# The two row norms ahead of the dilated layer as one expression on GpSimd

**Trace summary.** One profiled execution on the slowest core, in us unless ns is written; L12 is line 12 of the kernel. 1 busy time (PEld: TensorE's weight loads), 2 busy tenths in 40 slices (PEclk: granted clock), 3 DMA queues, 4 the chain that ended last, 5 costly groups with the idle time before them and its releaser, 6 DMA issues.

```text
span 2060.7 us, 26397 instructions
## 1 busy us (share of the span) xinstructions
PE 2013.2 (98%) x9835; PEld 1660.3 (81%) x9850; DVE 1234.6 (60%) x1374; ACT 1021.5 (50%) x1313; POOL 292.0 (14%) x365
## 2 busy tenths in 40 slices
PE   8999989899999999999999999999999999999998
PEld 6888878788888888878788887777778888788887
DVE  5545798865556545898855455555555555445544
ACT  5444675554444445675554445454545444455443
POOL 1000468200000000576200002111100000000000
PEclk9999999999999999999999999999999999999999
DMA  7544554445555555454445554343435554415552
GB/s 268 188 183 181 178 195 158 153 172 191 188 184 196 183 184 190 171 197 157 150 183 195 184 182 144 142 145 142 143 110 199 191 192 155 157 59 214 184 185 100
DMA packets 54626, 354.15 MB, mean 172 GB/s; under 512 B 7696, under 2 KB 8336, under 8 KB 12816
## 3 DMA queue, kind: packets, MB, share of 16 engines
q1 hardware_dynamic: 53968, 352.51, 47.6%
q10 hardware_dynamic: 576, 0.53, 0.1%
HBM read 351.97 MB, written 1.05 MB: 171 GB/s over the span
## 4 chain that ended last, share of the span: by engine, by line
PE 91%; ACT 3%; DVE 2%; POOL 1%; DVEq 1%; issue 1%; POOLq 1%; DMA 0%; SPq 0%; ACTq 0%
PE psum L1924 65%; PE psum L1975 17%; PE psum L2053 2%; PE psum L1990 1%; PE psum L2393 1%; PE psum L2414 1%; DVEq L1347 1%; PE psum L2400 1%; PE psum L1936 1%; PE psum L2254 1%; PE psum L2101 0%; POOL arena L1752 0%; DVE wlo L1090 0%; ACT whi L574 0%; DMA raw<-w_stream 0%
## 5 line engine op out<-in xcount | busy, mean ns | idle before, releaser
L1090 DVE TENSOR_TENSOR wlo<-raw,whi 128x2048 fp32r<-128x2048 f32 x325 | 760.4, 2342 | 400.1 <-ACT whi L574 397.9
L1924 PE MATMUL psum<-whi,xTh 128*128 128x512 f32 (+1 forms) x1936 | 770.8, 398 | 5.8 <-DVE xTl L1107 5.4
L1924 PE MATMUL psum<-whi,xTl 128*128 128x512 f32 (+1 forms) x1936 | 751.9, 388 | 0.0
L1924 PE MATMUL psum<-wlo,xTh 128*128 128x512 f32 (+1 forms) x1936 | 751.8, 388 | 0.0
L574 ACT ACTIVATE whi<-raw 128x2048 fp32r<-128x2048 f32 x325 | 622.1, 1917 | 247.8 <-PE psum L1975 151.2
L1924 PEld LDWEIGHTS psum<-whi,xTh 128*128 128x128 f32 x1936 | 366.5, 189 | 82.2 <-issue 6.4
L1924 PEld LDWEIGHTS psum<-whi,xTl 128*128 128x128 f32 x1936 | 366.1, 189 | 76.2
L1924 PEld LDWEIGHTS psum<-wlo,xTh 128*128 128x128 f32 x1936 | 367.1, 190 | 68.5
L1975 PE MATMUL psum<-whi,braT 128*128 128x512 f32 x1056 | 337.8, 390 | 0.0
L1975 PEld LDWEIGHTS psum<-whi,braT 128*128 128x128 f32 x1056 | 198.2, 188 | 41.2
L1975 PE MATMUL psum<-wlo,braT 128*128 128x512 f32 x528 | 205.6, 389 | 0.0
(11 more groups left out here) (251 smaller groups left out, 1455.0 us busy)
## 6 DMA issues: line engine op xcount, KB each, us to landing
raw<-w_stream SPq DMA_DIRECT2D x326, 1024.0 KB, 4.8
bias<-chunks SPq DMA_DIRECT2D x18, 256.0 KB, 5.2
x<-x_in SPq DMA_DIRECT2D x2, 512.0 KB, 5.0
raw<-w_stream SPq DMA_DIRECT2D x4, 256.0 KB, 7.5
arena<-gate_w SPq DMA_DIRECT2D x2, 512.0 KB, 5.4
arena<-fins SPq DMA_DIRECT2D x2, 512.0 KB, 5.7
con<-consts SPq DMA_DIRECT2D x1, 720.0 KB, 11.0
out<-x ACTq DMA_DIRECT2D x2, 256.0 KB, 2.3
```

What stands on the lines that cost most here:

```text
L1090: TT(wlo[:, r], raw[:, r], whi[:, r].bitcast(F32), ALU.subtract).then_inc(lo_done, 1)
L1924: ins = pe.matmul(dst(rb), s(kt)[:, rows], w[:, r, at_:at_ + cols], start=start and n == 0 and k == 0, stop=stop and n == len(kts) - 1 and ...
```

**Starting point.**

- time, median of three: 2062.32 us
- profiled execution's own time: 2062.44 us
- its span in the trace: 2060.7 us
- PE busy: 2013.2 us, 98%
- DVE busy: 1234.6 us, 60%
- ACT busy: 1021.5 us, 50%
- POOL busy: 292.0 us, 14%
- chain that ended last, PE: 91%
- chain that ended last, POOL: 1%
- mean granted clock of the core: 0.992

**Task.**

```python
def first_block(x, ...):
    ...
    return rms_norm(x, final_norm)

def rmsnorm(x, g):
    xf = x.astype(jnp.float32)
    y = xf * lax.rsqrt(jnp.mean(xf * xf, axis=-1, keepdims=True) + RMS_EPS) * g.astype(jnp.float32)
    return y.astype(x.dtype)

def second_block(x, a_norm, a_w_in, ...):
    h = x
    for i in range(DEPTH):
        ...
            h = h + dilated_mixer(rmsnorm(h, a_norm[j]), a_w_in[j], a_w_out[j])
```

**Change tried.** The factor of the two norms in a row is written as one expression. With A the sum of squares of `x` and B that of `d_x`, before it was 1/sqrt(A/D + eps) times 1/sqrt(B/(A/D + eps)/D + eps). Now it is 1/sqrt((B + eps D (A/D + eps))/D). The parts that need A and the first half of B are computed once these are there, for which ScalarE signals a new semaphore; `double_rms` waits for the last squares after that. A power whose result nothing reads any more stays in the first part.

```diff
@@ program
+        first_ss = sem("squares_but_the_last")
@@ ScalarE, dil
                 act.wait_ge(x_done, b.x + 4)
                 half_squares(1, 0)
                 act.wait_ge(xg_done, 2)
-                half_squares(0, 1)
+                half_squares(0, 1, first_ss)
                 norm_hi(b, 1)
                 act.wait_ge(xg_done, 4)
                 half_squares(1, 1, ss_done)
@@ GpSimd, double_rms
-                wait(ss_done, b.norm * 2 + 2)
-                TT(ss_f, ss8[:, 0:4], ss8[:, 4:8], ALU.add)
+                wait(first_ss, 2)
+                TT(ss_f[:, 0:2], ss8[:, 0:2], ss8[:, 4:6], ALU.add)
                 pool.drain()
                 TS(rs_f, ss_f[:, 0:2], 1.0 / D, EPS, ALU.mult, ALU.add)
                 pool.drain()
+                TS(ss_f[:, 2:4], rs_f, EPS * D, None, ALU.mult)
+                pool.drain()
+                TT(ss_f[:, 2:4], ss_f[:, 2:4], ss8[:, 2:4], ALU.add)
                 TT(rs_f, rs_f, mhalf[:, 0:2], ALU.pow)
                 pool.drain()
-                TT(rs, rs_f, rs_f, ALU.mult)
+                wait(ss_done, b.norm * 2 + 2)
+                TT(ss_f[:, 2:4], ss_f[:, 2:4], ss8[:, 6:8], ALU.add)
                 pool.drain()
-                TT(rs, rs, ss_f[:, 2:4], ALU.mult)
+                TS(rs, ss_f[:, 2:4], 1.0 / D, None, ALU.mult)
                 pool.drain()
-                TS(rs, rs, 1.0 / D, EPS, ALU.mult, ALU.add)
-                pool.drain()
-                TT(rs, rs, mhalf[:, 0:2], ALU.pow)
-                pool.drain()
-                TT(rs, rs, rs_f, ALU.mult).then_inc(r_done, 1)
+                TT(rs, rs, mhalf[:, 0:2], ALU.pow).then_inc(r_done, 1)
```

**Outcome.** Run time stayed within half a per cent, down by 0.35%.

| | before | after |
|---|---|---|
| median, this comparison (6 runs each) | 2061.73 us | 2054.22 us |
| lowest to highest | 2060.07 to 2062.59 | 2052.45 to 2055.93 |
| profiled execution's own time | 2062.44 us | 2054.30 us |
| its span | 2060.7 us | 2052.5 us |

The ratio is 0.9965, with a 95% interval from 0.9955 to 0.9975: the kernel became faster by 7.5 us, 5 to 9 by the interval. The measured time lies 1.4 us under the low end of the predicted range.

A forecast was written before the change was run, and what follows sets the result against it. The prediction took TensorE to bound the kernel where the change acts. Removing 4.56 us of wait and 1.36 us of half clock gives 5.9 us; with some possibly given back at the rotation, it predicted 2056.8 us, between 2055.6 and 2060.0.

The forecast's parts named there:

- the starting point: Time of the kernel before from which the forecast gain was subtracted: 2062.32 us, the median of three runs.
- GpSimd is held by VectorE's `wlo`, not slow by itself: In `double_rms`: two GpSimd operations took 2.31 and 2.04 us beside `wlo`, against 0.2 to 0.7 us undisturbed.
- The chain's last operation, a power, ends 0.4 us before VectorE begins: GpSimd's three operations after the last sum end at 1245.2 us, 0.4 us before VectorE's `wlo`.
- The part of the chain that starts early may lose 0.3 us to a `wlo`: Five GpSimd operations behind `first_ss` (1240.56 us) have 3 us and may lose 0.3 us to `wlo`.
- 4.56 us of wait plus 1.36 us of half clock, 5.9 us: TensorE at `residue_scales`: no wait before the small matmuls, and the next six no longer at about half clock.
- GpSimd's rotation of the scaled rows, which TensorE needs next, may be held by `wlo` a second time, for about 2059 us: Rotation ends about 1256.6 us, just when TensorE wants it; if `wlo` holds its last operation, TensorE waits 2.3 us.
- the prediction's point, 2056.8 us: The single forecast time for the changed kernel, 2056.8 us; faster by over 0.2% was given chance 0.72.
- The clock would fall again behind that wait: Strongest way to slower: rotation's hold doubles, clock falls, 4.6 + 1.4 us, a like wait next unit; 2063 us, slower 0.03.
- The range, 2055.6 to 2060.0 us: Bounds given around the forecast 2056.8 us for the changed kernel's time.
- the allowance for the rotation: Part of the point set aside for a possible TensorE wait of 2.3 us on a held rotation; 0.4 us.

**Why the prediction missed: the mechanism and the local sum held, the starting point and the margin did not.**

The main cause of the measured outcome is that GpSimd's chain for the two norms now ends before VectorE starts its next two `wlo` operations (each makes the low part of a 128x2048 weight slot), so that TensorE does not stand idle for the result. Before, two of the chain's eight operations took 2.31 and 2.04 us because VectorE was making `wlo` beside them, the chain took 7.6 us, TensorE waited 4.6 us for it, and its next matmuls ran at half clock (0.50 granted, the lower of the two levels, 1.2 and 2.4 GHz). After, the three operations behind the last sum of squares take 1.4 us and TensorE waits for nothing. Three traces of the changed kernel each gained 6.0 us at this place, measured by the starts of the same weight loads between 1244 and 1258 us of the kernel before.

Point by point:

- *GpSimd is held by VectorE's `wlo`, not slow by itself.* Right. With the old eight operations kept and VectorE made to wait until they were through, the same two took 0.20 and 0.19 us and the chain 3.6 us. With the new expression but a late start, other operations fell under `wlo` and took 2.13 and 2.07 us, and the time stayed at 2062.35 us. The Trainium skill's page "SBUF — State Buffer", section "Who interferes with whom", says that a VectorE instruction with two SBUF inputs contends with a GpSimd instruction that reads SBUF, that the contention is an exclusive lock, and that the order of issue decides which of them is blocked. The traces agree: `wlo` has two SBUF inputs, and an operation that started 0.02 us behind it ran 2.33 us; beside VectorE's operations with PSUM as one input GpSimd kept 0.2 to 0.7 us.
- *The chain's last operation, a power, ends 0.4 us before VectorE begins.* Right: 0.43 us. *The part of the chain that starts early may lose 0.3 us to a `wlo`.* It lost 0.13 us (0.33 us in place of 0.20) and had time to spare.
- *4.56 us of wait plus 1.36 us of half clock, 5.9 us.* Right within 0.15 us at the place: 6.04 us.
- *GpSimd's rotation of the scaled rows, which TensorE needs next, may be held by `wlo` a second time, for about 2059 us.* It didn't happen in the changed kernel, by 0.38 us: the rotation's last operation started that much ahead of the next `wlo`, and TensorE did not wait. It did happen when VectorE's `wlo` was put behind the result: TensorE waited 2.0 us for the rotation, and of 4.7 us gained 2.2 were lost. The danger was real, and the prediction's point, 2056.8 us, stands 0.4 us above what its sum gives, 2062.32 - 5.92 = 2056.4. *The clock would fall again behind that wait.* It stayed whole there (1.00).
- *The starting point.* The sum was taken from 2062.32 us, the median of three runs. The later medians of the same kernel were 2061.73, 2061.44, 2061.38 and 2061.90 us, so the start was 0.4 to 0.9 us too high.
- *The range, 2055.6 to 2060.0 us.* This is the step that failed. Its low end lay only 0.8 us under the sum's own 2056.4 us; what could make the time still shorter, a starting point too high and scatter of the rest of the kernel, was put at nothing without a reason. Of the 2.6 us between the point and the measured 2054.22 us, 0.6 are the starting point (2061.73 us in that comparison), 0.4 the allowance for the rotation, 0.1 the place, and 1.5 are the rest, by which the difference of the medians, 7.5 us, goes beyond the 6.04 us of the place. Medians of the changed kernel came out at 2054.22, 2054.87 and 2055.71 us, 7.5, 6.6 and 5.7 us below before: single comparisons of one pair of kernels differ by nearly 2 us, and the interval of each (about 5 to 9, 4 to 9 and 4 to 9 us) holds 6.04. Part of the scatter can be seen in the traces: 250 us behind the change TensorE has 2.1 us of idle time in both kernels, and the clock fell behind it in two of three traces of the changed kernel and in both of the kernel before. Where it stayed whole, that stretch was 1.6 us shorter. Such stretches come and go elsewhere too: between 301 and 311 us, long before the changed code, there is one in all three traces of the changed kernel and in one of the two of the kernel before (from 300 to 308 us the granted clock was 0.79 in the first trace after and 1.00 in the first before), and at 1244 us, before the place, traces already stand up to 1.0 us ahead of the first trace of the kernel before and up to 0.7 us behind it. How much of the 1.5 us each source made in the medians of six is not shown.

The mean of the three differences is 6.6 us, 0.6 us above the 6.04 us seen at the place. In the three traces of the changed kernel the later stretch at half clock was missing once, 1.6 us in one of three, or 0.5 us in the mean. Whether it falls a little more rarely in the changed kernel, or that is chance of so few traces, stays open.

Of the two parts of the change, the early start alone (the first norm's parts computed while the sums come, with the old expression) gained 4.8 us at the place (2056.10 us), the new expression alone nothing (2062.35 us); with the early start in place, the shorter tail is worth the last 1.2 us, since with the old expression the fifth operation behind the last sum starts 0.02 us behind VectorE's `wlo` and is held for all of it.

**What to carry to other kernels.**

A short chain on GpSimd is priced by what VectorE does beside it, not by the number of its operations: look at whether each operation starts before or behind a long VectorE operation with two SBUF inputs, since one that started 0.02 us behind it took 2.1 us more, of which TensorE waited 1.2. When a stall goes away, follow the next few handoffs and write down the slack of each (here 0.38 us), since engines don't all move forward by the same amount. And give a range for a median of few runs at least the scatter between such medians (here 1.5 us from lowest to highest for the changed kernel and 0.9 us for the one before), beside what the mechanism leaves uncertain.

**What the runs showed of the hardware that was not expected.**

Small GpSimd operations go one to each `wlo`, though the second `wlo` follows the first without a gap (4.49 us for two that take 2.29 us each alone). With the new expression started late, an add ran from 1245.94 to 1248.07 us and the scaling behind it began only 0.16 us later, inside the second `wlo`, and lost that one too (2.07 us).

The holding goes both ways. In the trace of the kernel before, GpSimd began an operation of 2.40 us 0.22 us ahead of a `wlo`, and there it was the `wlo` that took 4.32 us in place of 2.29:

```profile
282.32 2.40 POOL L1807 TENSOR_TENSOR arena<-arena 128x1024 f32<-128x1024 f32 x1
```

```profile
282.54 4.32 DVE L1090 TENSOR_TENSOR wlo<-raw,whi 128x2048 fp32r<-128x2048 f32 x1 [0.26 <-issue]
```

When GpSimd started a short operation 0.38 us ahead of a `wlo` in the changed kernel (0.46 us at 1255.21, `wlo` at 1255.59), neither was lengthened. The two overlap by only 0.08 us in the trace, which is no more than the records of two `wlo` in a row do.

Of TensorE's clock: the wait of 1.2 us in front of the small matmuls left it whole, and so did the wait of 2.0 us for the rotation; that of 4.3 to 4.6 us was followed by matmuls at half clock in all three traces that had it; and the idle time of 2.1 us near 1500 us went either way, in two executions of one and the same kernel. The length of one idle time alone did not decide it.
